# 384 tokens through the dense expert sweeps, 128 through gathered expert rows

## The edit

The sweeps, the gate table and the spilled units keep only the first 384 tokens (DT); the tables and their blocks become smaller, and all loops of ScalarE, VectorE and GpSimd are written out. The last 128 tokens lie one to a partition. Their experts are chosen first. For each of the 128 chosen experts (slots) GpSimd issues an indirect DMA that brings one row of 4 KB of `u` to each partition, six buffers in rotation; VectorE multiplies it with the token and accumulates the dot product. These 128 steps are spread over the first sweep. After a GELU and the gate, 128 rows of `v` are fetched the same way over the second sweep, and VectorE adds each, weighed, to an accumulator; at the end TensorE transposes it into the columns 384 to 511 of the same PSUM banks. The split weights get a third buffer. GpSimd makes the rest of the first 40 tiles (32 before). One-hot columns are made by GpSimd and ScalarE alone. Some semaphores are shared with later stages, which changes only the values waited for.

```diff
+DT = T - P
+OWN = T // P - 1
+RANKED = [OWN, *range(OWN)]
 GT = 4
-GB = 32
+GB = 16
...
-AHEAD, SPREAD, REST = 32, 64, 32
-GQ = 4
+AHEAD, SPREAD, REST = 48, 72, 8
+GQ = 8
+NSLOT = PH * TOPK
+BY_POOL, TURN = 40, 44
...
+def batches_of(n):
+    j = n - AHEAD
+    if not 0 <= j < SPREAD:
+        return range(0)
+    return range(j + (j + 2) // 3, j + 1 + (j + 3) // 3)
...
+def dots_before(n):
+    if n <= AHEAD:
+        return 2 * max(0, n - BY_POOL + 2)
+    if n <= AHEAD + SPREAD:
+        return 20 + batches_of(n - 1).stop
+    return 20 + BATCHES + (3 * (n - AHEAD - SPREAD) + 1) // 2
...
+def mixes_before(g):
+    return min(NSLOT, max(0, g - 2) + max(0, g // 16))
...
     def slot(n):
-        return (base + n) % 2
+        return (2, (base + 1) % 2, base % 2)[n % 3]
...
             for ch in range(DC):
                 for j, (part, u) in enumerate(((0, uh), (1, uh), (0, ul))):
-                    mm = M(e.ps[:, n % 2, :], u[:, slot(n), ch * P:(ch + 1) * P], x[part][:, ch],
+                    mm = M(e.ps[:, n % 2, 0:DT], u[slot(n)][:, ch * P:(ch + 1) * P], x[part][:, ch, 0:DT],
                            start=(ch == 0 and j == 0), stop=(ch == DC - 1 and j == 2))
...
                 for j, (v, w) in enumerate(((uh, mb.wh), (uh, mb.wl), (ul, mb.wh))):
-                    mm = M(e.ps[:, o, :], v[:, slot(NK + g), col], w[:, g % 2], start=(first and j == 0),
+                    mm = M(e.ps[:, o, 0:DT], v[n][:, col], w[:, g % 2], start=(first and j == 0),
                            stop=(last and j == 2))
                 if last:
-                    mm.then_inc(mixed, 1)
+                    pe.wait_ge(rows_used, 2 * NSLOT)
+                    M(e.ps[:, o, DT:T], own.acc[:, o], c["ident"]).then_inc(mixed, 1)
...
+        spill(NK - 1)
+        act.wait_ge(rows_used, NSLOT)
+        mine.at(act, "gelu")
+        A_(own.dots, own.dots, ACT.Gelu).then_inc(mine.sem, 1)
+        round_w(0)
+        for g in range(NK - 1):
+            if g + 2 < NK:
+                hi(act, NK + g + 2)
+            round_w(g + 1)
...
+        def fetch(s):
+
+            part, i = divmod(s, NSLOT)
+            b = s % len(own.rows)
+            ids = (own.u_ids, own.v_ids)[part].bitcast(U32)
+            if s >= len(own.rows):
+                pool.wait_ge(rows_used, s - len(own.rows) + 1)
+            nc.gpsimd.indirect_dma_start(own.rows[b], None, (u_rows, v_rows)[part],
+                                         bass.IndirectOffsetOnAxis(ap=ids[:, i:i + 1], axis=0)).then_inc(rows_in[b], 16)
...
+        def dot(s):
+            y = block(s)
+            V.scalar_tensor_tensor(out=y, in0=y, scalar=1.0, in1=own.x, op0=ALU.mult, op1=ALU.mult,
+                                   accum_out=own.dots[:, s:s + 1]).then_inc(rows_used, 1)
...
+        def add(s):
+            y, w = block(NSLOT + s), own.dots[:, s:s + 1]
...
+                dve.wait_ge(rows_used, NSLOT + s)
+                ins = V.scalar_tensor_tensor(out=own.acc, in0=y, scalar=w, in1=own.acc, op0=ALU.mult, op1=ALU.add)
+            ins.then_inc(rows_used, 1)
...
+        for n in range(BY_POOL - 2, NK):
+            lo(dve, V, n + 2)
...
+            for m in batches_of(n + 1):
+                hots(m)
+            for s in dots_of(n):
+                dot(s)
...
+        for g in range(NK - 1):
+            weigh(g + 1)
+            if g + 2 < NK:
+                lo(dve, V, NK + g + 2)
+            rest(g + 1)
+            for s in mixes_of(g):
+                add(s)
```

More of the change, by code:

```diff
@@ L429, in phase_peer @@
     weighed, rounded, ready, mixed = (e.sem(n) for n in ("weighed", "w_rounded", "w_ready", "mixed"))
+    mine = Steps(e.sem("own"), ["turn", "left", "right", "row_id", "offset", "to_int", "gelu", "gate", "done"])
+    rows_in, rows_used = [e.sem(f"rows_in{i}") for i in range(len(own.rows))], e.sem("rows_used")
     st = Steps(e.sem("topk"), ["cand", "max1", "idx1", "drop", "max2", "idx2", "split", "cvt", "change", "choose",
                                "ranks", "eq", "mul", "red"])
-    soft = Steps(e.sem("topk_soft"), ["sum", "recip"])
-    batches = T // GT
+    soft = Steps(e.sem("gated"), ["sum", "recip", "scale"])
     order = list(range(2, DC)) + [0, 1]
     units, unit_in = e.sq, mb.gel
+    uh, ul = ([w[:, 0], w[:, 1], third] for w, third in zip(wt, spare))
     def ring(n):
@@ L459, in pe_program, with own_columns, hidden @@
         pe.sem_inc(outer, GR)
-        def hidden(it, step, n):
-            pe.wait_ge(e.lo_done, it * step + (base + n + 1))
-            pe.wait_ge(gelu_done, it * step + (n + 1))
+        def own_columns():
+            for ch in range(DC):
+                for part in range(2):
+                    mm = M(e.ps[:, 2 + ch // 4, ch % 4 * P:(ch % 4 + 1) * P], x[part][:, ch, DT:T].bitcast(F32), c["ident"],
+                           start=(part == 0), stop=(part == 1))
+            mm.then_inc(mine.sem, 1)
+        def hidden(it, n):
+            pe.wait_ge(e.lo_done, it * LOOP + (base + n + 1))
+            pe.wait_ge(gelu_done, it * LOOP + (n + 1))
             for ch in range(DC):
                 for j, (part, u) in enumerate(((0, uh), (1, uh), (0, ul))):
-                    mm = M(e.ps[:, n % 2, :], u[:, slot(n), ch * P:(ch + 1) * P], x[part][:, ch],
+                    mm = M(e.ps[:, n % 2, 0:DT], u[slot(n)][:, ch * P:(ch + 1) * P], x[part][:, ch, 0:DT],
                            start=(ch == 0 and j == 0), stop=(ch == DC - 1 and j == 2))
@@ L482, in outers, with mix @@
             mm.then_inc(outer, 1)
-        def mix(it, g, first, last):
-            pe.wait_ge(e.lo_done, it * 8 + (base + NK + g + 1))
-            pe.wait_ge(ready, it * 8 + (g + 1))
+        def mix(it, g, first=False, last=False):
+            pe.wait_ge(e.lo_done, it * LOOP + (base + NK + g + 1))
+            pe.wait_ge(ready, it * LOOP + (g + 1))
             for o in order:
                 if first and o == 4:
-                    pe.wait_ge(stored, batches + 4)
+                    pe.wait_ge(stored, BATCHES + 4)
                 if first and o == 0:
@@ L501, in mix @@
             if not last:
                 mm.then_inc(e.tiles_used, 1)
[L504 to L510, removed]
+        own_columns()
+        with pe.Fori(0, AHEAD // LOOP - 1) as it:
+            for n in range(LOOP):
+                hidden(it, n)
+        for n in range(AHEAD - LOOP, TURN):
+            hidden(0, n)
@@ L511, in pe_program @@
+        soft.at(pe, "sum", nb)
+        for b in range(OWN):
             for j, y in enumerate((k.row, k.col, k.gate)):
-                mm = nc.tensor.transpose(e.ps[:, 4 + n, j * P:(j + 1) * P], y[:, n].rearrange("p h r -> p (h r)"),
+                mm = nc.tensor.transpose(e.ps[:, 4 + b, j * P:(j + 1) * P], y[:, b].rearrange("p h r -> p (h r)"),
                                          c["ident"])
             mm.then_inc(turned, 1)
[L515 to L530, removed]
+        for n in range(TURN, AHEAD):
+            hidden(0, n)
+        with pe.Fori(0, SPREAD // LOOP) as it:
+            for n in range(AHEAD, AHEAD + LOOP):
+                hidden(it, n)
+                for m in batches_of(n):
+                    outers(it, m)
@@ L531, in pe_program @@
+        for n in range(NK - REST, NK):
+            hidden(0, n)
+        for g in range(4):
+            mix(0, g, first=(g == 0))
+        with pe.Fori(0, (NK - 8) // LOOP) as it:
+            for g in range(4, 4 + LOOP):
+                mix(it, g)
+        for g in range(NK - 4, NK):
+            mix(0, g, last=(g == NK - 1))
         pe.wait_ge(mixed, DC)
@@ L552, in columns, with gelu, spill @@
-        def columns(it, m):
-            act.wait_ge(outer, it * 16 + (m + 1))
+        def gelu(n):
+            act.wait_ge(e.tiles_used, base + n + 5)
+            act.wait_ge(spilled[n % SLOTS], 16 * (n // SLOTS + 1))
+            A_(units[:, n % SLOTS, 0:DT], e.ps[:, n % 2, 0:DT], ACT.Gelu).then_inc(gelu_done, 1)
+        def spill(n):
+            act.wait_ge(gelu_done, n + 3)
+            act.dma_start(e.htab[n], units[:, n % SLOTS, 0:DT]).then_inc(spilled[n % SLOTS], 16)
+        def columns(m):
+            act.wait_ge(outer, m + 1)
@@ L583, in act_program @@
-        for n in range(4):
-            hi(act, 0, 4, n + 1)
-            gelu(0, 4, n)
-            if n:
[L587 to L617, removed]
-            evac(it, 2 * n + 1)
-            if n % 2 == 0 and more:
-                columns(it, 2 * n + 1 + GR)
-            if n % 4 == 3:
-                save(it, n // 4)
@@ L624, in act_program @@
-        with act.Fori(0, SPREAD // 8 - 1) as it:
-            for n in range(8):
-                table_step(it, n, True)
-        for n in range(8):
-            table_step(SPREAD // 8 - 1, n, n < 4)
-        with act.Fori(0, REST // 4 - 1) as it:
-            for n in range(AHEAD + SPREAD, AHEAD + SPREAD + 4):
-                tile(it, n)
-        for n in range(NK - 4, NK - 1):
-            tile(0, n)
-        hi(act, 0, 4, NK)
-        round_w(0, 0)
-        gelu(0, 4, NK - 1)
```

(211 more changed lines are left out.)

183 lines of the change are left out of this document (69 added, 114 removed).

## The program it belongs to

```python
def _peer(x, w_query, sub_keys, u_emb, v_emb):
...
    def block(xb):
...
        ids = jnp.take_along_axis(cand_id, pos, axis=-1).reshape(tb, PEER_HEADS * PEER_TOPK)
        gate = jax.nn.softmax(top_s, axis=-1).reshape(tb, PEER_HEADS * PEER_TOPK)
        u = u_emb[ids]
        act = jax.nn.gelu(jnp.einsum('ted,td->te', u, xb).astype(jnp.float32), approximate=False)
        w = (gate * act).astype(xb.dtype)
        return jnp.einsum('te,ted->td', w, v_emb[ids])
```

## The kernel as it stood

| | |
|---|---|
| median of 3 runs | 3,545.12 us |
| profiled execution | 3,545.21 us, span 3,543.5 us |
| TensorE busy (weight loads beside it) | 3,460.3 us, 98% (2,972.3 us) |
| VectorE, ScalarE, GpSimd busy | 1,769.6 us (50%), 1,265.5 us, 504.1 us |
| mean granted TensorE clock | 0.987 |
| first sweep (`hidden` and `outers`) | 498.5 to 1,318 us, 820 us |
| gate-table matmuls inside it | 1,024 passes for 512 matmuls, 686.1 to 1,144.1 us |
| second sweep (`mix`) | 1,318.1 to 2,014.5 us, 696 us |
| read from and written to HBM | 344.91 and 69.21 MB, 117 GB/s over the span |

### Its profile

The page is one execution under the profiler, slowest core; times in us unless marked ns, Lnnn a source line. Parts: engine busy times, 40 slices in busy tenths (PEclk is TensorE's granted clock), DMA queues, the critical chain, the costliest instruction groups (busy, mean ns, idle before and its releaser), DMA issues. The chain is left out here.

```text
span 3543.5 us, 52582 instructions
## 1 busy us (share of the span) xinstructions
PE 3460.3 (98%) x19484; PEld 2972.3 (84%) x19484; DVE 1769.6 (50%) x3403; ACT 1265.5 (36%) x1838; POOL 504.1 (14%) x428
## 2 busy tenths in 40 slices
PE   8999999999999999999999999999999999899999
PEld 8966787888888888888888899998889789768887
DVE  7344699666665224444444543335445456654343
ACT  4244322466665332222322332233223333333222
POOL 0100125433332001111111010010100000111011
PEclk9989999999999999999999999999999989999999
DMA  4200224355555546666666322222222100023222
GB/s 150 78 18 19 90 96 141 126 181 184 186 186 184 186 153 193 190 191 195 193 191 197 127 91 99 84 96 75 93 87 78 60 1 1 31 78 104 93 97 75
DMA packets 115448, 416.07 MB, mean 117 GB/s; under 512 B 14192, under 2 KB 14320, under 8 KB 113008
## 3 DMA queue, kind: packets, MB, share of 16 engines
q1 hardware_dynamic: 75632, 279.93, 24.1%
q0 software_dynamic: 18944, 67.12, 6.5%
q10 hardware_dynamic: 20736, 67.12, 5.0%
HBM read 344.91 MB, written 69.21 MB: 117 GB/s over the span
## 5 line engine op out<-in xcount | busy, mean ns | idle before, releaser
L451 DVE TENSOR_TENSOR w_lo<-ring,w_hi 128x1024 fp32r<-128x1024 f32 x224 | 274.7, 1226 | 699.3 <-ACT w_hi L447 699.3
L185 DVE TENSOR_TENSOR w_lo<-ring,w_hi 128x1024 fp32r<-128x1024 f32 (+2 forms) x157 | 205.9, 1312 | 550.4 <-ACT w_hi L179 550.4
L447 ACT ACTIVATE w_hi<-ring 128x1024 fp32r<-128x1024 f32 x255 | 270.3, 1060 | 507.1 <-PE ps L497 485.3
L467 PE MATMUL ps<-hn_hi,w_hi 128*128 128x512 f32 x1024 | 405.1, 396 | 4.7 <-POOL w_lo L451 4.7
L467 PE MATMUL ps<-hn_lo,w_hi 128*128 128x512 f32 x1024 | 398.8, 389 | 0.0
L467 PE MATMUL ps<-hn_hi,w_lo 128*128 128x512 f32 x1024 | 398.7, 389 | 0.0
L497 PE MATMUL ps<-units_hi,w_hi 128*128 128x512 f32 x1024 | 398.3, 389 | 0.0
L497 PE MATMUL ps<-units_lo,w_hi 128*128 128x512 f32 x1024 | 398.3, 389 | 0.0
L497 PE MATMUL ps<-units_hi,w_lo 128*128 128x512 f32 x1024 | 398.3, 389 | 0.0
L179 ACT ACTIVATE w_hi<-ring 128x1024 fp32r<-128x1024 f32 (+2 forms) x170 | 190.0, 1118 | 436.4 <-PE ps L245 363.4
L245 PE MATMUL ps<-f_hn_hi,w_hi 128*128 128x264 f32 (+1 forms) x1056 | 281.5, 321 | 9.3 <-DVE f_hn_lo L872 8.5
(11 more groups left out here) (437 smaller groups left out, 6817.6 us busy)
## 6 DMA issues: line engine op xcount, KB each, us to landing
ring<-in_w_uv SPq DMA_DIRECT2D x256, 512.0 KB, 3.3
ring<-in_f_up SPq DMA_DIRECT2D x88, 512.0 KB, 3.2
expert_units<-scratch ACTq DMA_DIRECT2D x128, 256.0 KB, 2.8
gate_table<-peer ACTq DMA_DIRECT2D x16, 2048.0 KB, 7.2
peer<-gate_table POOLq DMA_DIRECT2D x32, 1024.0 KB, 8.0
peer<-expert_units POOLq DMA_DIRECT2D x128, 256.0 KB, 3.7
ring<-in_w_in SPq DMA_DIRECT2D x29, 512.0 KB, 3.3
ring<-in_w_late SPq DMA_DIRECT2D x25, 512.0 KB, 3.2
```

The costliest lines, as they stand in the source:

```text
L185: self.nc.vector.tensor_tensor(self.l[:, self.slot(k), 0:self.cols], e.ring[:, self.ring(k), 0:self.cols], self.h[:, self.slot(k), 0:self. ...
L447: A_(uh[:, slot(n)], e.ring[:, ring(n), 0:D], ACT.Copy).then_inc(e.hi_done, 1)
L451: ops.tensor_tensor(ul[:, slot(n)], e.ring[:, ring(n), 0:D], uh[:, slot(n)].bitcast(F32), ALU.subtract).then_inc(e.lo_done, 1)
L467: mm = M(e.ps[:, n % 2, :], u[:, slot(n), ch * P:(ch + 1) * P], x[part][:, ch], start=(ch == 0 and j == 0), stop=(ch == DC - 1 and j == 2))
```

## Expected

TensorE was taken to bound both sweeps, with DMA over it in the second: 640 us for the first, 600 for the second, 10 lost between, so 1,516 becomes 1,250 to 1,260, some 260 less: 3,280 us, between 3,200 and 3,390.

## Timing with the edit

The edit saved 8.6% of the run time.

The changed kernel takes 3,240.64 us (median of 4 runs, 3,233.74 to 3,248.18), beside 3,545.46 us for the kernel before on the same chip: a ratio of 0.9139, with a 95% interval of 0.9113 to 0.9164, or 305 us less.

A forecast was written before the change was run, and what follows sets the result against it.

The forecast's parts named there:

- The pace of a matmul with 384 columns: Both sweeps, TensorE: about 0.172 us each, on the line between 264 and 512 columns; removes 6,144 x 0.055 = 336 us.
- The gate table: First sweep, TensorE: 124 us go to 1,024 passes that build the table; a quarter less is another 31 us.
- The first sweep: Forecast at 640 us with some mutual waits; in the table stretch VectorE has 4.8 us, TensorE 5.4 us a tile.
- The term for a one-hot row: Table stretch of the first sweep, VectorE: 5.3 x 0.42 us within its 4.8 us of work a tile.
- VectorE's passes: Both sweeps: 256 added passes over 1,024 columns, expected at 1.3 us each from a 527-column one of 0.768 us.
- The DMA engines as what sets the second sweep's pace: Second sweep: 4.56 us of DMA a tile, over TensorE's 4.1; so about 4.7 us a tile, 600 us.
- The boundary between the sweeps: Between the sweeps: 10 us lost where the last dot products must be through before the first weights.
- The way to the other side: Both sweeps run at the gather's pace, 256 x 6.5 = 1,660 us; kernel about 3,690 us; chance of slower 0.04.

The follow-up runs named there:

- neither: Changed kernel with only the first 6 of 256 row gathers and VectorE's 256 passes cut from 1,024 columns to 1: 3,202.22 us, ratio 0.9027.
- gathers alone: Changed kernel with all 256 gathers, but VectorE's passes cut from 1,024 columns to 1: 3,219.72 us, ratio 0.9065.

## Afterwards

### Why the prediction was right, and which terms were off

The forecast was 3,280 us, between 3,200 and 3,390; the kernel takes 3,240.64 us in place of 3,545.46 us. The main cause of the gain is that TensorE, which bounds both expert sweeps, passes 384 columns through each of 6,144 matmuls instead of 512. With 512 columns put back in both sweeps, and all gathers, VectorE passes and loads left in, the kernel took 3,522.38 us: 282 of the 305 us went away. With the first sweep alone put back it took 3,382.86 us.

- **The pace of a matmul with 384 columns** was read between 120 ns (264 columns) and 226.5 ns (512 columns) as 172 ns. Right: 2,598 matmuls in 450 us, 173 ns each, wherever nothing is waited for. The weight loads, whose records last 188 ns, overlap and set no floor. The Trainium skill, page "TensorE: Matmul & The Clock Gate", section "Single matmul latency", gives (398 + N) / 2.4 ns for one bf16 matmul at full clock, and so, as an estimate, 326 ns for 384 columns; the trace, whose matmuls are float32, has 334 ns for such a record, near it. The Trainium skill, the same page, section "Back-to-back issue gap", has about 131 ns for each matmul in a sustained stream with 512 columns; the trace has 226.5 ns, and the measurement decides.
- **The gate table**, which is built inside the first sweep and is a quarter smaller, was to bring 31 us. Consistent: with all columns put back, 28 us of gain were left, and the first sweep took 784.6 us in place of 819.6. No run undid the table alone.
- **The first sweep** was forecast at 640 us, with VectorE at 4.8 of 5.4 us a tile. It takes 631 us. VectorE is busy for 371 of the 390 us from 700 to 1,090 us, and TensorE for 387: near, but not over. The term for a one-hot row was too small: 0.42 us taken, 0.555 us measured in the mean.
- **VectorE's passes** were put at 1.3 us; they take 1.23 and 1.28 us. Alone they cost no time: with all 256 passes and only six gathers the kernel takes 3,198.70 us, with neither 3,202.22 us.
- **The DMA engines as what sets the second sweep's pace**: too large in size, and not quite the mechanism. This step makes 39 of the 49 us by which the two sweeps were forecast too long. It charged 4.56 us of DMA time a tile, and with waits 4.7, which is 600 us, and 10 us for the gap between the sweeps. Measured are 570.7 us with a gap of 13.7 us, so 4.35 us a tile. TensorE stayed the busiest side, with 542.8 of the 570.7 us, beside a DMA share of 0.91. It waited because single loads came late and not because every tile did: all 14 waits of VectorE for units are for the first unit load behind one of the 14 gate loads of 1.5 MB in the same queue. The sum took the packets' times at a load of 0.61 as a price that each byte must pay. From 1,200 to 1,690 us the weight tiles' queue used 33.6% and the software queue (units, gates, gathers) 59.9% of the engines: of 4.35 us, 1.46 and 2.61 us, in place of 1.6 and 2.96. The packets needed some tenth less each, and the same engines moved 339 GB/s at a share of 0.96 where they had moved 189 GB/s at 0.61.
- **What the gathered tokens cost**: with gathers alone the kernel takes 3,219.72 us, with neither 3,202.22 us, with both gathers and passes 3,240.64 us. So the loads cost 17.5 us, and full passes on top of them another 21 us; by the two sweeps of the profiled runs it is 21.6 and 15.5. The Trainium skill, page "DMA: Bandwidth & Descriptors", section "Specifications", has about 358 GB/s as the limit of one core on HBM; the rates here over 450 us, 339 and 346 GB/s at shares of 0.96 and 0.97, lie a little under it. Over the 15 us of the gap, though, 379 GB/s were moved, and 403 with the gathers alone, so it is no ceiling for a short stretch, and the measurement decides.
- **The boundary between the sweeps**, where the last dot products must be through before the first weights, was put at 10 us and took 13.7. Without the gathers it is 2.4 us, so most of it is the wait for a late gather: one of the last three of `u` rows was issued behind 3 MB of gates and landed after 24 us, where the median is 7.9 us. With one of the two gate loads moved behind the boundary the wait there was 7.5 us, so 6 us of it went with the order in the queue (one profiled run of each). The Trainium skill, page "DMA: Bandwidth & Descriptors", section "Two DMAs through the same engine are not ordered", says that within one queue of one engine descriptors start in order; the late gather fits that.
- **The way to the other side**, a gather that holds GpSimd or its queue for over 6.5 us, did not come: a gather's record on GpSimd lasts 1.1 to 1.4 us, and though the rows of `v` land after 7.9 us, up to six gathers are under way at once.

### What to carry to other kernels

Where the pace of one engine is known for two sizes of an operation, and both lie above its floor, the size between them can be priced from the line between. Price the resource that the change loads anew as well, but take DMA packet times read at part load with care: here those read at a share of 0.61 were some tenth longer than at 0.96, and the forecast from them erred on the slow side. A share of busy time also hides the order in a queue: look at what small load is issued right behind a bulk load. Work on an idle engine can be free by itself and still cost time once another resource is full; test the two together and apart.

### What the runs showed of the hardware that I had not expected

The DMA engines kept 339 to 346 GB/s for 450 us with scattered rows of 4 KB in the mix, and the landing of a 512 KB weight tile grew only from 3.3 to 6.0 us (median).

After the gap at the boundary TensorE's clock was for a short time at the lower of its two levels. Two windows of the changed kernel, the gap and the 54 us behind it:

```profile
1131.00:1146.00 15.00, 1.28 (x5) 1.21 (x5) 7.30 (x12) 2.80 (x5) 5.74 (x4) 0.68 1.01 379
1146.00:1200.00 54.00, 54.00 (x302) 53.78 (x301) 37.56 (x48) 17.92 (x24) 18.51 (x24) 0.96 0.84 285
```

The granted clock is 0.68 in the gap and 0.96 behind it, though TensorE is busy there for all 54 us; it makes 302 matmuls, where the full pace would give 312. From 1,144.8 to 1,150 us the granted clock is 0.50, the lower level, and the matmuls follow each other after 0.32 us; behind that it is after 0.173. So a wait of 14 us cost some 2 us more than its own length. How short a wait can be without this the runs don't settle: behind a boundary wait of 2.4 us the clock was 1.00 in the kernel with passes alone, but 0.89 from 1,131 to 1,146 us in the one with neither. Short waits inside the sweep cost more than their length as well. From 1,200 to 1,650 us the changed kernel makes 116 matmuls fewer than the kernel without gathers, worth 20.1 us, while it waits 13.9 us; from 1,300 to 1,350 us its granted clock is 0.97.

VectorE's one-hot operation (128 columns) has a median of 337 ns, but a mean of 555 ns and a longest record of 1,819 ns; before, the mean was 422 ns. Its mean stays at 509 to 517 ns without gathers, so most of this isn't theirs. The long ones lie beside GpSimd's own one-hot work:

```profile
852.28 3.01 DVE L840 TENSOR_SCALAR peer<-const_tab,turned 128x128 f32<-128x128 f32 x4
857.49 2.13 DVE L840 TENSOR_SCALAR peer<-const_tab,turned 128x128 f32<-128x128 f32 x8
853.46 1.05 POOL L684 TENSOR_TENSOR peer<-const_tab,turned 128x512 f32<-128x512 f32 x1
854.60 1.51 POOL L688 TENSOR_SCALAR peer<-peer 128x512 f32<-128x512 f32 x1
```

Four operations beside it took 3.01 us, eight without it 2.13 us. GpSimd makes fewer such blocks than before (48 in place of 64), and no run took them away, so why the mean rose is not shown.
